# Moving the tails of two of three early RG-LRU units out of the norm tiles and into the first two slots of a hybrid decoder kernel

## What was changed

Only unit 0 is finished among the norm tiles, and its pieces stand up to two tiles later. Units 1 and 2 end in the slots: `lru(t)` now gives units for t = -2 and -1, so slot 0 does for unit 2 what a slot does for `lru(t - 1)`, and for unit 1 what it does for `lru(t - 2)`, and slot 1 does the latter for unit 2. Unit 1 has its gate matmuls, gates and `la` in the norm stage; of unit 2 only the input projection, the tap and the convolution are left there. `act_lm(1)` stands between norm stage and slot 0.

| step | tile before (r = 0, 1, 2) | tile after |
|---|---|---|
| projection j=0 | 5, 9, 13 | 5, 9, 13 |
| projection j=1 | 6, 10, 14 | 6, 10, slot 0 |
| tap (ScalarE) | 7, 11, 15 | 7, 11, 15 |
| convolution (VectorE) | 7, 11, 15 | 8, 12, 16 |
| bf16 copy | 8, 12, 16 | 9, 13, slot 0 |
| gate matmuls | 8, 12, 16 | 10, 14, slot 0 |
| gates, `la` | 9, 13, behind the tiles | 11, 15, slot 0 |
| `lm`, `lm2` | 10, 14, scalar stage | 12; before and in slot 0; slots 0 and 1 |
| scan (VectorE) | 11, 15, scalar stage | 13, slot 0, slot 1 |

```diff
@@ -90,7 +90,7 @@
 
 def lru(t):
 
-    return t + LEAD if t >= 0 else -1
+    return t + LEAD if t >= -2 else -1
 
 
 def sample_groups(r):
@@ -559,10 +559,10 @@
                 if i == 4 * r + 5:
                     self.pe_l0(e, r, 0)
                     self.pe_l1(e, r, 0)
-                if i == 4 * r + 6:
+                if r < 2 and i == 4 * r + 6:
                     self.pe_l0(e, r, 1)
                     self.pe_l1(e, r, 1)
-                if i == 4 * r + 8:
+                if r < 2 and i == 4 * r + 10:
                     self.pe_pax(e, r)
         e.wait_ge(self.xn_ok.s, self.xn_ok[NT - 1])
         self.pe_zba(e, NT - 1).then_inc(*self.sc_pe.up("zba"))
@@ -1077,6 +1077,7 @@
         self.act_setup(e)
         self.act_norm(e)
         e.wait_ge(self.d_row.s, self.d_row[1])
+        self.act_lm(e, 1)
         for t in range(NSLOT):
             self.act_we(e, t - 2)
             self.act_dex(e, t)
@@ -1153,24 +1154,20 @@
             for r in range(LEAD):
                 if i == 4 * r + 7:
                     self.act_ltap(e, r)
-                if i == 4 * r + 8:
+                if r < 2 and i == 4 * r + 9:
                     self.act_lx16(e, r)
-                if i == 4 * r + 9:
+                if r < 2 and i == 4 * r + 11:
                     self.act_gates(e, r)
                     self.act_la(e, r)
-                if i == 4 * r + 10:
+                if r == 0 and i == 12:
                     self.act_lm(e, r)
                     self.act_lm2(e, r)
-        self.act_gates(e, 2)
         e.wait_ge(self.sc_dve.s, self.sc_dve["zba"])
         e.activation(out=self.beta[:], in_=self.zba[:, :, 0:8], func=AF.Tanh, scale=0.5).then_inc(*self.sc_act.up("beta"))
-        self.act_la(e, 2)
         e.wait_ge(self.sc_dve.s, self.sc_dve["dt"])
         v = t.of(e.activation(out=self.gs_tmp[:], in_=self.gs_tmp[:], func=AF.Exp))
         e.wait_ge(t.s, v)
         e.activation(out=self.gs_tmp[:], in_=self.gs_tmp[:], func=AF.Ln, bias=1.0).then_inc(*self.sc_act.up("sp"))
-        self.act_lm(e, 2)
-        self.act_lm2(e, 2)
         flat = lambda x: x[:].rearrange("p t h -> p (t h)")
         e.wait_ge(self.sc_dve.s, self.sc_dve["gc"])
         e.activation(out=flat(self.egc), in_=self.bank(3)[:, 0:136], func=AF.Exp).then_inc(*self.sc_act.up("egc"))
@@ -1634,10 +1631,10 @@
                                 in1=self.vecs[:, V_NPRE:V_NPRE + 8].unsqueeze(2).broadcast_to([128, KC, 128]), op=ALU.mult).then_inc(
                     *self.xn_ok.up(n))
             for r in range(LEAD):
-                if i == 4 * r + 7:
+                if i == 4 * r + 8:
                     for k in range(3):
                         self.dve_lconv(e, r, k)
-                if i == 4 * r + 11:
+                if r == 0 and i == 13:
                     self.dve_lsc(e, r)
         e.wait_ge(self.sc_pe.s, self.sc_pe["zba"])
         e.tensor_copy(out=self.zba[:].rearrange("p t c -> p (t c)"), in_=self.bank(2)[:, 0:NT * 16]).then_inc(*self.sc_dve.up("zba"))
@@ -1659,7 +1656,6 @@
                         in1=self.selc[:].unsqueeze(2).broadcast_to([128, 16, 8]), op=ALU.mult).then_inc(*self.sc_dve.up("gsel"))
         e.wait_ge(self.sc_pe.s, self.sc_pe["egc"])
         e.tensor_copy(out=self.gcum[:].rearrange("p t h -> p (t h)"), in_=self.bank(3)[:, 0:136]).then_inc(*self.sc_dve.up("gc"))
-        self.dve_lsc(e, 2)
         e.wait_ge(self.sc_pe.s, self.sc_pe["rows"])
         for k, b in enumerate((4, 5, 3, 2, 6)):
             m = 128 if k == 4 else 512
@@ -2081,14 +2077,15 @@
         e.tensor_scalar(out=self.maskn_b[:], in0=self.uincl_b[:], scalar1=-1.0, scalar2=30000.0, op0=ALU.add, op1=ALU.mult).then_inc(
             *self.k_pool.up("mask"))
         self.pool_lw(e, 0)
-        for r in range(LEAD):
-            self.pool_lig(e, r)
-            self.pool_lbx(e, r)
-            if r + 1 < LEAD:
-                self.pool_lfx(e, r + 1)
-            self.pool_laa(e, r)
-            self.pool_lb(e, r)
-            self.pool_lout(e, r)
+        self.pool_lfx(e, 1)
+        self.pool_lig(e, 0)
+        self.pool_lbx(e, 0)
+        self.pool_laa(e, 0)
+        self.pool_lb(e, 0)
+        self.pool_lfx(e, 2)
+        self.pool_lout(e, 0)
+        self.pool_lig(e, 1)
+        self.pool_lbx(e, 1)
         e.wait_ge(self.k_pool.s, self.k_pool["mask"])
         e.wait_ge(self.sc_act.s, self.sc_act["rowE"])
 
@@ -2404,12 +2401,10 @@
                 e.dma_start(out=self.st_tmp[:, D:D + 3072], in_=self.sgc).then_inc(*self.d_state.up(1))
                 e.dma_start(out=self.st_tmp2[:], in_=self.slh).then_inc(*self.d_state.up(2))
         self.sp_lo(e, 0)
-        self.sp_lo(e, 1)
         e.wait_ge(self.sc_dve.s, self.sc_dve["rowG"])
         e.dma_start(out=self.row_d[0], in_=self.rowG[:]).then_inc(*self.d_row.up(0))
         e.wait_ge(self.sc_act.s, self.sc_act["rowE"])
         e.dma_start(out=self.row_d[1], in_=self.rowE[:]).then_inc(*self.d_row.up(1))
-        self.sp_lo(e, 2)
         e.wait_ge(self.d_row.s, self.d_row[1])
         for t in range(-1, NSLOT):
             self.sp_row(e, t + 1, 0)
```

## What the kernel has to compute

```python
u = rms_norm(x, norm_pre)                       # norm stage, 17 tiles of 128 positions
z = einsum('btd,de->bte', u, w_in)              # lru_x, lru_gate, q|k|v, ...
xc = causal_depthwise_conv(lru_x, ...) + b      # 4 taps
r, ig = sigmoid(xc @ wa + ba), sigmoid(xc @ wx + bx)      # block diagonal, 8 blocks of 128
log_a = 8 * r * log_sigmoid(a_logit); a = exp(log_a)
b = sqrt(1 - exp(2 * log_a)) * ig * xc
h = scan(h = a * h + b);  lru_out = h * silu(lru_gate)
```

## The kernel as it stood

| | |
|---|---|
| median of 3 runs | 1302.22 us (1298.31, 1302.22, 1327.6) |
| profiled execution | 1303.95 us; span of its slowest core 1302.3 us |
| spans of the 8 cores | 1281.1 to 1302.3 us |
| norm tiles end (copy of `zba`), core 0 | 83.35 us |
| first work of slot 0 that needs `Gr`, core 0 | 107.95 us |

### Profiler output for the unedited kernel

One profiled execution on the slowest core, in us unless ns is written; L12 is line 12 of the kernel. 1 busy time (PEld: TensorE's weight loads), 2 busy tenths in 40 slices (PEclk: granted clock), 3 DMA queues, 4 the chain that ended last, 5 costly groups with the idle time before them and its releaser, 6 DMA issues.

```text
span 1302.3 us, 28660 instructions; the slowest of 8 cores (1281.1 to 1302.3 us)
## 1 busy us (share of the span) xinstructions
PE 1043.4 (80%) x7379; PEld 595.6 (46%) x7379; DVE 875.4 (67%) x1814; ACT 848.0 (65%) x1618; POOL 760.3 (58%) x945
## 2 busy tenths in 40 slices
PE   2664778888788777878878877876589999999994
PEld 2342445444445444444545444444246544445572
DVE  3653899999999977889888998997324522222221
ACT  3653889888888787777878787877331234444463
POOL 3233687877868787787887887776323223223332
PEclk9767999999999889999999999988688999999997
DMA  9702162362542442353463161353895431213221
GB/s 201 189 5 46 29 95 53 57 89 38 79 69 44 77 99 47 76 91 70 83 112 81 34 121 42 70 111 55 176 307 162 129 122 56 95 62 97 98 89 74
DMA packets 90188, 118.17 MB, mean 91 GB/s; under 512 B 8521, under 2 KB 62921, under 8 KB 88754
## 3 DMA queue, kind: packets, MB, share of 16 engines
q1 hardware_dynamic: 78002, 92.71, 26.8%
q0 software_dynamic: 12032, 23.63, 14.3%
HBM read 112.16 MB, written 38.27 MB: 116 GB/s over the span
## 4 chain that ended last, share of the span: by engine, by line
PE 46%; issue 15%; DVE 13%; ACT 11%; POOL 8%; DMA 5%; POOLq 1%; DVEq 0%; ACTq 0%; SPq 0%
PE ps L953 18%; PE ps L613 5%; PE ps L1070 4%; PE ps L620 4%; DVE s_cv L1687 4%; DMA s_Er<-row_scratch 2%; DVE s_rw L1788 2%; DMA s_xt<-xp 2%; ACT s_yT L1318 2%; PE ps L770 2%; ACT L1358 2%; PE ps L779 2%; PE ps L993 1%; ACT s_rs L1358 1%; ACT s_cv L1194 1%
## 5 line engine op out<-in xcount | busy, mean ns | idle before, releaser
L1687 DVE SCALAR_TENSOR_TENSOR s_cv<-ps,s_vecs,s_cv 128x509 f32<-128x509 f32 (+2 forms) x288 | 212.8, 739 | 20.5 <-ACT s_cv L1194 17.8
L613 PE MATMUL ps<-s_xn,s_gw 128*128 128x512 bf16 x512 | 142.9, 404 | 38.0 <-DVE s_zc L1693 21.3
L1788 DVE TENSOR_TENSOR s_rw<-ps,s_p2I 128x512 bf16<-128x512 f32 x196 | 134.0, 683 | 34.4 <-PE ps L770 33.8
L1318 ACT CAST s_yT<-ps 128x512 bf16<-128x512 f32 x192 | 111.8, 582 | 59.5 <-PE ps L779 58.7
L620 PE MATMUL ps<-s_xn,s_gw 128*128 128x512 bf16 x512 | 140.5, 399 | 1.7 <-ACT s_wT L1334 1.3
L2003 DVE SCALAR_TENSOR_TENSOR s_ms<-s_ms,ps 128x512 f32<-128x512 f32 (+2 forms) x80 | 47.5, 606 | 94.6 <-PE ps L953 79.0
L2388 POOL TENSOR_TENSOR s_yt<-s_yt,s_xr 128x1024 f32<-128x1024 f32 x17 | 40.1, 2356 | 112.9 <-DVE s_yt L2010 112.9
L770 PE MATMUL ps<-s_nA,s_yT 128*128 128x128 bf16 x768 | 75.7, 222 | 32.3 <-ACT s_yT L1318 29.4
L1519 ACT ACTIVATE s_ms<-ps 128x512 f32<-128x512 f32 (+2 forms) x80 | 40.0, 533 | 92.5 <-PE ps L953 72.3
L2010 DVE SCALAR_TENSOR_TENSOR s_yt<-s_yt,s_ssD,s_npb 128x1024 f32<-128x1024 f32 x17 | 22.6, 1328 | 112.3 <-ACT s_ssD L1138 112.3
L2375 POOL TENSOR_TENSOR s_mgd<-s_ms 128x512 bf16<-128x512 f32 (+2 forms) x40 | 44.0, 1105 | 91.9 <-DVE s_ms L2003 91.9
(11 more groups left out here) (344 smaller groups left out, 3022.3 us busy)
## 6 DMA issues: line engine op xcount, KB each, us to landing
s_Gr<-row_scratch SPq DMA_DIRECT2D x34, 256.0 KB, 3.7
s_Er<-row_scratch SPq DMA_DIRECT2D x34, 256.0 KB, 6.0
s_xt<-xp SPq DMA_DIRECT2D x16, 512.0 KB, 10.8
s_gw<-winr POOLq DMA_DIRECT2D x32, 256.0 KB, 7.8
s_xr<-xp SPq DMA_DIRECT2D x16, 512.0 KB, 4.2
yp<-s_yt SPq DMA_DIRECT2D x16, 512.0 KB, 2.9
s_s<-sgS SPq DMA_DIRECT2D x24, 256.0 KB, 6.6
o_sgs<-s_s SPq DMA_DIRECT2D x24, 256.0 KB, 4.5
```

The source lines that it names most:

```text
L613: e.matmul(self.bank(b), lhsT=self.gw[h % 2][j][:, k, :], rhs=self.xn[:, k, s * 512:s * 512 + 512], start=(k == 0), stop=False)
L1318: e.copy(out=self.pick(self.yT, self.yTS, q)[:], in_=self.bank(3).rearrange(G3, t=128)).then_inc(*self.y_ok.up((q, k)))
L1687: ins = e.scalar_tensor_tensor(out=out[:, sh:512], in0=z[:, 0:512 - sh], scalar=w, in1=out[:, sh:512], op0=ALU.mult, op1=ALU.add)
L1788: e.tensor_tensor(out=self.rw[0][:], in0=self.bank(3).rearrange(G3, t=128), in1=self.p2I[:].unsqueeze(1).broadcast_to([128, 4, 128]), op=A ...
```

## A guess before measuring

No engine was at its peak, so waits within each stretch decide. Norm 2.6, scalar 0, slot 0's 0.8, 0.9 and 0.3, slot 1 0 sum to +4.6 us: 1302.2 to 1306.8 us, range 1295.5 to 1316.

## On the chip

Run time stayed within half a per cent, up by 0.28%.

The changed kernel takes 1303.63 us as the median of its runs, against 1301.22 for the kernel before in runs beside it: ratio **1.0028 [1.0016, 1.0040]**. That is some 0.3% slower, far inside 2%. In a later comparison the same kernel had 1304.54, ratio 1.0012 [1.0001, 1.0023]. It was +3.6 us in the later comparison. Some runs of every kernel are longer by some per cent, with a lower granted clock on one die or both (up to 1396.82 us here); the medians count them, the ratios and the mean spans don't, so a ratio isn't the quotient of two medians.

The account below looks back on a forecast made before the run.

Parts of the forecast that it names:

- The replay of the norm stage: Norm tiles replayed from tile 11 at 51.4: `zba` copy at 86.5 (projection at low clock level) or 85.0 (high).
- where tile 11 starts: Norm stage: tile 11's load doesn't move and lands at 51.4; ScalarE starts it there instead of 53.06, gaining 1.7 us.
- the norm term of +2.6: Norm stage: `zba` copied 2.6 us later than 83.35, between ends of +1.65 and +3.1.
- The scalar stage at 0: From `zba` copy to first subtraction: unchanged at 24.6 us, term 0 with ends -0.3 and +0.3.
- the estimate of +2.8: Scalar stage: by the skill page's cost of a table switch, two loads would put it at +2.8 (2 x 1.38).
- `laa` ahead of the mask, +0.8: Slot 0, GpSimd: unit 1's `laa` between subtraction and mask delays the mask and `gI` by 0.8 us.
- The gate projection in slot 0, +0.9: Slot 0, TensorE: four of unit 2's matmuls ahead of projection (0, 2) cost 0.9 us, ends 0.9 and 2.4.
- `la` and `lm` ahead of the next `gI`, +0.3: Slot 0, ScalarE: unit 2's `lm` waits for `laa` and holds slot 1's `gI`; +0.3 us, ends 0 and 0.8.
- Slot 1 at 0: Slot 1: unit 2's `lm2`, scan and three GpSimd steps cost 0, ends 0 and 1.1 us.
- The norm stage gets shorter: Rival: ScalarE alone sets the norm tiles and slot 0 hides all additions; -2 to -5 us, chance 0.20.
- The slots give it back: Rival: later slots absorb their delays, leaving only the norm stage's +2.6, 1304.8 us; chance 0.12.
- The clock rival: Rival: TensorE's clock stays low through slots 1 and 2, each some 12.7 us longer; 1332 us, chance 0.02.

Follow-up runs that it names:

- the second profile: Profile of the control, the changed kernel unedited, run once more in a later comparison: 1304.54 us, ratio 1.0012 against the kernel before.
- the tails alone: Against the changed kernel: units 1 and 2 still end in the slots, but pieces left among the norm tiles keep their tiles of before; 1299.66 us, ratio 0.9989.
- the tiles alone: Against the kernel before: convolution, copy, gates and scan at the changed kernel's later tiles, units still finished before slot 0; 1302.62 us, ratio 1.0014.
- the early gate projection: Changed kernel with unit 2's gate projection and Silu in the norm stage: 1307.12 us, repeated 1305.37; the same on the combined best version: 1295.09 us.

## Looking back

### Why the prediction was right or wrong

- **Sign and size of the whole.** +4.6 was forecast. The median rose by 2.4, the ratio of 1.0028 is 3.6 us of 1301.22, and the mean span rose by 3.6. 1303.63 is 3.2 below the 1306.8 forecast, of which 1.0 is only the kernel before, which ran at 1301.22 and not at the 1302.22 that the sum started from.
- **The replay of the norm stage** gave 35.1 (low level) or 33.6 us (high level) from tile 11 to the copy, 34.55 for the value taken. Core 0 had 34.55, and the means of eight cores were 34.84 and 34.69. Its marks held too: gates of unit 1 20.7 behind tile 11 (replay 21.2), last `x16` 28.4 (29.0). Taking out the waits it names gained 0.9 for the projection and 2.5 for the convolution. Both are shown.
- **The first term that was mis-sized: where tile 11 starts.** The prediction held that "its load is issued once `x16` of tile 7 has freed the buffer, and that doesn't move", and so let it land at 51.4 again. It was issued and landed earlier (core 0, the issue and its time to landing; answers to the earlier trace rows):

```profile
36.11 0.35 SPq L2398 DMA_DIRECT2D s_xt<-xp  x1
...
s_xt<-xp SPq DMA_DIRECT2D x1, 512.0 KB, 13.8
```

  That is 49.9 instead of 51.4 here, 49.8 in the second profile. So the norm term of +2.6 measured +1.2 on core 0 (84.53 - 83.35), and +0.9 and +1.6 as the means of the cores. The copy at 84.5 lies halfway between the "near 86" and before. One part of the error is that core 0, chosen as the slowest, had its tile 11 landed a microsecond later than the mean of the cores (50.4, from issue and landing on each). The other is that the one profile of before is late as a whole: in the eleven profiles of the other kernels this mean lies between 48.7 and 49.6. It does so with the tails alone (48.7) and with the tiles alone (49.3) too, and up to `x16` of tile 7, which frees the buffer, all of them do what before does in the same order (that `x16` was at 36.12 on core 0 before, at 35.28 and 35.91 after). So the new order doesn't explain the earlier load, and the spread from execution to execution is the likely cause; a second profile of before would show it.
- **The scalar stage at 0.** Roughly right for after: from the copy to the first subtraction 23.83 on core 0, and 24.17 and 24.87 as means, against 24.70. But the ten profiles of kernels without unit 2's tail in this stage average 23.8 (23.1 to 24.9), and the two with it, before and the tiles alone, have 24.7. So the term is more likely -0.9, outside its ends of 0.3; which step gives it isn't shown. ScalarE's first function is 1.30 after the start of its table load (85.05, 86.35, above), and the second load, at 87.69, has its function at 88.99. The Trainium skill (ScalarE: Activation LUTs, What ACT_TABLE_LOAD costs) counts 2.66 us for a switch with a drain of 1.38; no room is left for that between load and function, nor ahead of the load at 87.69, as the function before it ran until 87.62; so the estimate of +2.8 that hung on it fell.
- **`laa` ahead of the mask, +0.8.** Right: 3.25 against 2.43 from subtraction to `gI`, and 2.43 with `laa` behind the mask.
- **The gate projection in slot 0, +0.9.** Right in slot 0: 19.47 with it and 18.57 without it. The cost differs by core: slot 0 is 18.9 to 20.4 in the second profile of after, and 18.4 to 18.6 without the projection. The upper end of 2.4 is out, as four of its eight matmuls lie where the tap doesn't wait for them.
- **The second term that was mis-sized: `la` and `lm` ahead of the next `gI`, +0.3.** Slot 0 without the gate projection is still 18.57 against 17.84, +0.7. The prediction looked for it in ScalarE's `lm`, of whose wait a part reaches `gI`. The rows show another wait: GpSimd has `laa` of unit 2 between the next subtraction and its mask, just as with unit 1, and `gI` waits for the mask. GpSimd before, then in the kernel with the early gate projection, with its `gI` (core 0):

```profile
125.81 1.04 POOL L2206 TENSOR_TENSOR s_dd<-s_Gr,s_gcum 128x512 f32<-128x512 f32 x1
126.99 1.16 POOL L2213 TENSOR_TENSOR s_dd<-s_dd,s_maskn 128x512 f32<-128x512 f32 x1
```

```profile
125.05 1.04 POOL L2208 TENSOR_TENSOR s_dd<-s_Gr,s_gcum 128x512 f32<-128x512 f32 x1
126.06 1.03 POOL L2291 TENSOR_TENSOR s_lm<-s_la 128x512 f32<-128x512 f32 x1
127.06 1.15 POOL L2215 TENSOR_TENSOR s_dd<-s_dd,s_maskn 128x512 f32<-128x512 f32 x1
128.29 0.63 ACT L1314 ACTIVATE s_gI<-s_dd 128x512 f32<-128x512 f32 x1 [0.39 <-POOL s_dd L2215]
```

  As means of the cores it takes 15.33 from slot 0's `gI` to this subtraction, against 15.41 before, and 3.24 from there to slot 1's `gI`, against 2.43. So `la` with its table load costs nothing, and the +0.8 of the first mask is paid a second time. The prediction counted it once.
- **The sum** is 4.6 against the 4.2 at slot 5 (second profile), in part by luck: the norm stage was 1.0 too high and this term 0.5 too low.
- **Slot 1 at 0.** Right: 21.35 against 21.39.
- **The rivals.** "The norm stage gets shorter" is what the tails do by themselves (-3.1 from tile 11 to the copy) and what the spacing prevents, through the two waits that spoke against it. "The slots give it back" isn't seen up to slot 5, where +4.2 of after is all there. At the last `gI` it is 3.7, but from slot 5 to there the twelve profiles take 684.9 to 688.7 us (before 687.2), so 0.5 says nothing. The clock rival is out: slot 1 had 1.00 in the second profile, and 21.35 us.

**Open:** what takes back the shorter slot 0. The kernel with `laa` behind the mask, and both with the early gate projection, reached slot 5 earlier than the kernel they were made from, by 0.6 to 2.7 us, and ended level or later over the runs. The profiles hold one execution each, in which the mean span varies by a microsecond or two, so neither the place nor, for two of the three, the loss itself can be read off them. Only for the early gate projection on top of after is the loss clear of noise.

### What to carry to other kernels

Side work with table loads belongs ahead of a tile that is still waiting for its load: there the 5 us of unit 0's gates made ScalarE start tile 11 only 1.6 to 1.9 us behind its landing (tails alone, and before), and two tiles later they stand in full where no load hides them, with the waits for the other engines on top. If a step in front of a wait costs something in one iteration, look for the same order in the next: `laa` ahead of the mask was paid twice and counted once. Ask of each piece that stands ahead of the last tile whether a wait of the next stage would hide it; the convolution cost 2.4 us at one place and nothing 8 us later. When a stage is bound by a load at its head, replay it relative to the load's landing and give the landing a range of its own, from all cores and, if there are several profiles, from all of them: here the replay was within 0.3 us and the landing was off by 1.5.

### What the runs showed of the hardware

**Four matmuls of 512 columns in 1.22 us, between 1.03 and 1.91.** In the first profile of after, core 0 ran every four matmuls of 512 columns of slots 1 and 2 in 1.22 us, or 436 ns each as the page counts it. The second profile has 1.03 and 379 ns, and slot 0 has 1.91. The groups of TensorE in slot 1, first of after, then of its second profile (columns: busy us, mean ns of one, idle before):

```profile
L620 PE MATMUL ps<-s_xn,s_gw 128*128 128x512 bf16 x12 | 3.7, 436 | 0.0
```

```profile
L620 PE MATMUL ps<-s_xn,s_gw 128*128 128x512 bf16 x12 | 3.1, 379 | 0.0
```

The table by stretch of after, core 0, slots 0 to 3 (columns as in the earlier trace rows; the clock is the third from the right):

```profile
111.60:131.65 20.05, 12.82 (x60) 5.75 (x61) 12.27 (x24) 11.56 (x18) 13.52 (x17) 0.63 0.11 34
131.65:154.50 22.85, 19.78 (x138) 11.27 (x137) 19.45 (x39) 17.51 (x32) 16.46 (x23) 0.77 0.26 41
154.50:179.40 24.90, 21.53 (x152) 11.94 (x151) 22.21 (x49) 20.21 (x39) 19.18 (x31) 0.81 0.46 79
179.40:204.20 24.80, 21.10 (x154) 11.88 (x153) 22.38 (x49) 20.58 (x40) 18.10 (x24) 0.86 0.40 67
```

The granted clock of these stretches was 0.77 to 0.86, where the second profile has 1.00 (2.4 GHz) from slot 1 on. It was so on cores 0 and 1 of one execution and, by the length of slot 2 (24.89 there, at most 24.5 elsewhere), on no other core of the twelve profiles, so it belongs to the execution, not to the change; read from that core alone it would have looked like a cost of it: slots 1 to 3 sum to 72.6 us here, and to 69.2 as the mean of the cores in the second profile.

**GpSimd beside a scan.** In slot 1 of after, core 0, an operation of GpSimd that takes 1.04 alone took twice that beside VectorE's scan (VectorE's row, then GpSimd's):

```profile
143.00 1.28 DVE L1921 TENSOR_TENSOR_SCAN s_lh<-s_la,s_lh,s_lb 128x512 f32<-128x512 f32 x1
```

```profile
143.07 2.05 POOL L2221 TENSOR_TENSOR s_gB<-s_gI,s_nbr 128x512 f32<-128x512 f32 x1 [1.00 <-DVE s_nbr L1733]
```

In slot 0 the same operation took 1.04 at 121.59, with no scan beside it, and 1.04 in slot 1 of before, which has no scan. The Trainium skill (SBUF — State Buffer, Who interferes with whom) says that a VectorE instruction with two SBUF inputs contends with a GpSimd instruction that reads SBUF. This trace agrees: the scan reads `la` and `lb`, and 1.0 us was added, of the 1.2 that were left of the scan. It cost nothing here, as slot 1 is as long as before (21.35 against 21.39).
